# Fixed numbers of products on zeros in TensorE's waits of a two-layer hybrid encoder

## Chip, cores and metric

One core of one Trainium2 chip runs the whole kernel. The metric is the device time of one execution in microseconds (us), lower is better; the runs shown before are three, with a median of 1752.06 us (1746.76 to 1752.73).

## What is computed

The reference is a bidirectional encoder of two layers on 256 tokens of 1024 features, all in fp32. Cut to what matters here:

```python
for i in range(2):
    proj = rmsnorm(h, norm_mix[i]) @ w_in[i]
    # two head groups (4 GLA heads, 4 HGRN2 heads), a chunkwise scan in each direction
    y = concat(gated_head_norm(bidir_gla(...)), gated_head_norm(bidir_gla(...)))
    h = h + y @ w_out[i]
    v = rmsnorm(h, norm_ffn[i])
    h = h + (swiglu(v) if i == 0 else moe_swiglu(v))      # the second: top 2 of 8 experts
    h = h + (p[i] @ w_ple_proj[i]) * sigmoid(rmsnorm(h, norm_ple[i]) @ w_ple_gate[i])
out = rmsnorm(h, norm_final)
```

## The kernel before

Each engine has its own program, written out by hand, and waits on semaphores; the order of the work is the order of these programs. Weights (1 MB each) come through a ring of 6 slots that SP fills. ScalarE makes the high half of a slot (`high`, L941), VectorE the low half (`low`, L1343), into a split ring of 3, and TensorE multiplies each pair of operands with three fp32r products (`three`, L542 to L544). A unit of weights is 48 products of 256 columns in the projections.

**Entry.** SP loads `h` and nine small tensors. TensorE waits for the small ones (`small_in`), transposes one of them (L597), then the 8 feature blocks of `h` (`turn_h`, L561). ScalarE and VectorE scale these into XH and XL and split the first weights; `project` then runs 19 pieces, each into a bank of PSUM, of which the last are gv 0, gv 1, hv 0, hv 1.

**Scan** (`scan`, L630). Six units: 0 and 1 hold two GLA heads each (64 rows per head), 2 to 5 one HGRN2 head each (128 rows). For a unit VectorE makes differences of the decay sums (`difference`, L1427 to L1440) and the diagonal factors (L1448, L1450), ScalarE exponentials, GpSimd products of them with q and k. Then TensorE makes the scores group by group (`scores`, L639): 8 score groups in units 0 and 1, 4 in the others, 32 in all, each of 8 instructions (part 0) or 6 (part 1), in four banks that are used in turn. VectorE masks each group (`mask`, L1547) and adds up the first parts (`add_up`, L1555). TensorE multiplies the sums with v (`weighted`, L652) two groups behind the scores. In between its masks VectorE makes the differences of later units: those of units 1 and 2 in the loop of unit 0, of unit u + 2 in the loop of unit u, up to 3. Before its first group TensorE waits for the eviction of hv 0 and hv 1 (L1477). The scores of group n wait for mask n - 4.

**Mixing chain** (`mix_out`). Gated head outputs (VectorE, L1533) are transposed on TensorE (L553), scaled into XH and XL (L953, L1373), and multiplied with four tiles of `w_out`; the sums go back to `h`, which is transposed for the next norm.

**Routing** (`route`, layer 1). Router products, a transpose of the logits (L748) after VectorE's copy (L1651), softmax and top 2 on VectorE and ScalarE, rank products (L754 to L758) after `rt_mask` (L1672), then `gather(0)` (L767) after the pick matrices (L1727). VectorE makes the table of jobs (`further_jobs`) ahead of `gather_low` (L1734). TensorE reads the number of jobs from that table and runs the expert jobs; job 0 waits for the first half of the gathered low parts.

**Last job's end** (`last_job_end`). The last hidden block is transposed (L777), split by ScalarE and VectorE (L1739), and multiplied with the last two units of down weights; then come the scatter, the last projections and the last norm.

ZB is a tile of zeros of one row and 512 columns; four products on it (L699) clear four banks ahead of the dense layer:

```python
        ZB = sb("ZB", [1, 512], BF16)
...
                for b in range(4):
                    mm(psum[b][:, :], ZB[0:1, 0:P], ZB[0:1, :], start=True, stop=False, skip_group_check=True)
```

Of the kernel before, what the change touches and what calls it, by code (L numbers as in the profile page):

```python
# [7 lines left out]
BF16 = mybir.dt.bfloat16  # L8
# [6 lines left out]
P = 128  # L15
# [169 lines left out]
def trunk_kernel(nc, x, p, w_in, gla_wg2, gla_bg, hg_lb_logits, gla_onorm, hg_onorm, w_out, norm_mix,  # L185
# [3 lines left out]
    with ctx:  # L189
        def sb(name, shape, dt=F32):  # L190
            return ctx.enter_context(nc.sbuf_tensor(name, shape, dt))
# [55 lines left out]
        RB = sb("RB", [P, T])  # L247
        WARM = sb("WARM", [P, 2])
        HST = sb("HST", [P, 4, 16])
        ZB = sb("ZB", [1, 512], BF16)  # L250
        RT = sb("RT", [P, 24, 16])
        IDX = sb("IDX", [P, NT, 8], U32)
        JC = sb("JC", [P, NJMAX + 1, 4])
# [32 lines left out]
        zeroed = sem("zeroed")  # L286
# [119 lines left out]
        def _(sp):  # L406
# [37 lines left out]
            for n, u in enumerate(UNITS):  # L444
                load(n, source(u))
                if n == 0:
                    for L in range(DEPTH):
                        sp.dma_start(PIN[:, L, :, :], p[L, 0].rearrange("(t p) d -> p t d", p=P)).then_inc(p_in, 16)
                if n == RING - 1:
                    sp.dma_start(CST[:, 0:O_ID], consts[:, 0:O_ID]).then_inc(masks_in, 16)  # L450
                    sp.wait_ge(zeroed, 1)
                    for L in range(DEPTH):
                        for d in range(2):
                            sp.dma_start(WG2[RANK * d:RANK * (d + 1), L, d, :], gla_wg2[L, d]).then_inc(wg2_in, 16)
# [67 lines left out]
        def data(eng, name):  # L522

            _, engine, n = number[name]
            if engine == "h":
                eng.wait_ge(h_piece, H_PIECE[name])
            else:
                eng.wait_ge(emptied[engine], n)
# [3 lines left out]
        def _(pe):  # L532
            mm = nc.tensor.matmul
# [16 lines left out]
            def transposes(bank, src):  # L550
                for kk in range(2):
                    for t in range(NT):
                        last = nc.tensor.transpose(bank[:, kk * T + t * P:kk * T + (t + 1) * P], src(kk, t), ident)  # L553
                last.then_inc(filled, 1)
# [30 lines left out]
            def tokens(bank, w, act, kt=KD, at=slice(0, FG), arrival=None):  # L585
# [7 lines left out]
                                 parts(w, ALL, k, at), k == 0 and (t == 0 or arrival is None), k == kt - 1)  # L593
                return last

            pe.wait_ge(small_in, 16 * NSMALL)
            nc.tensor.transpose(psum[7][:, 0:NROW], RV[:, :], ident[0:NROW, 0:NROW]).then_inc(filled, 1)  # L597

# [29 lines left out]
                                transposes(psum[1 + layer], lambda kk, t: PIN[:, layer, t, kk * P:(kk + 1) * P])  # L628

            def scan(L):  # L630
                data(pe, ("hv", 0, L))
                data(pe, ("hv", 1, L))

                def scores(g, ins):
                    n = L * NGROUP + g
                    if n >= 4:
                        pe.wait_ge(masked, n - 3)
                    for c, (k_ap, q_ap) in enumerate(ins):
                        last = mm(psum[4 + n % 4][:, c * P:(c + 1) * P], k_ap, q_ap, start=True, stop=True)  # L639
                    last.then_inc(score_full, 1)  # L640

                def weighted(g):
                    (_, _, _, head), t, part = [x for unit in SCORES for x in unit][g]
                    n = L * NGROUP + g
                    if part:
                        pe.wait_ge(masked, n + 1)
                    else:
                        pe.wait_ge(summed, L * SUMS[-1] + SUMS[g])
                    sources = [[t, t], [t, t, 1 - t]][part]
                    o = head_output(head, t)  # L650
                    for c, s in enumerate(sources):
                        last = mm(o, masked_scores(L, n)[:, c * P:(c + 1) * P], V[:, s, head * P:(head + 1) * P],  # L652
                                  start=(part == 0 and c == 0), stop=(part == 1 and c == 2),
                                  skip_group_check=True)
                    last.then_inc(av_done, 1)

                g = 0
                for u in range(6):
                    xb, n = decayed(L, u), L * 6 + u
                    pe.wait_ge(diag_ready, 2 * n + 2)  # L660
                    pe.wait_ge(decayed_ready, 10 * n + 4)
                    for (_, p0, kd, head), t, i in SCORES[u]:
                        dims, at = slice(p0, p0 + kd), slice(t * P, (t + 1) * P)

                        cross = 1 - t


                        groups = [[(xb[dims, 1, d, at], xb[dims, 0, d, at]) for d in range(2)] +
                                  [(xb[dims, s, 0, at], xb[dims, s, 1, at]) for s in (2, 3)],
                                  [(xb[dims, 4, 0, at], xb[dims, 4, 1, at]),  # L670
                                   (xb[dims, 6, 0, at], xb[dims, 5, 1, at]),
                                   (xb[dims, 7, cross, 0:P], xb[dims, 7, cross, P:2 * P])]]
                        if i == 1:
                            pe.wait_ge(decayed_ready, 10 * n + 10)
                        scores(g, groups[i])
                        for taken in TAKEN[g]:
                            weighted(taken)
                        g += 1
                for taken in TAKEN[NGROUP]:
                    weighted(taken)  # L680

            def mix_out(L):
                for b in range(4):
                    pe.wait_ge(y_ready, 3 * L + max(b, 1))
                    transposes(psum[4 + b], lambda kk, t: hn[:, t, (2 * b + kk) * P:(2 * b + kk + 1) * P])
                for n in range(4):
                    tokens(psum[n], cols(split(U0[("out", L, n)])), (XH, XL),
                           arrival=("yT", L) if n == 0 else None).then_inc(filled, 1)
                    if n:
                        data(pe, ("mix", L, n - 1))  # L690
                        turn_h(n - 1, 4 + n - 1)
                data(pe, ("mix", L, 3))
                turn_h(3, 7)
# [43 lines left out]
            def route():  # L737
                for k in range(KD):
                    if k % 2 == 0:
                        data(pe, ("normT", 4, k // 2))  # L740
                    if k == 0:
                        pe.wait_ge(router_ready, 1)
                    last = three(psum[4][0:NE, 0:T], parts((WRH, WRL), ALL, k), [UH[:, k, :], UL[:, k, :]],
                                 k == 0, k == KD - 1)
                last.then_inc(filled, 1)
                data(pe, "logitsT")
                for t in range(NT):
                    last = nc.tensor.transpose(psum[4][:, t * NE:(t + 1) * NE], GLT[0:NE, t * P:(t + 1) * P],  # L748
                                               ident[0:NE, 0:NE])
                last.then_inc(filled, 1)  # L750
                bank = psum[5]
                pe.wait_ge(rt_mask, 1)
                m = RT[:, 8, :]
                mm(bank[:, 0:8], tri, m[:, 0:8], start=True, stop=True)  # L754
                mm(bank[:, 8:16], ones, m[:, 0:8], start=True, stop=False)
                mm(bank[:, 8:16], tri, m[:, 8:16], start=False, stop=True)
                mm(bank[:, 16:24], ones, m[:, 0:8], start=True, stop=False)
                mm(bank[:, 16:24], ones, m[:, 8:16], start=False, stop=True).then_inc(filled, 1)  # L758
# [101 lines left out]
            def last_job_end(nj):  # L860
                pe.wait_ge(gathered, 2 * nj + 2)
                turn(CHUNKS, 4 * nj)
                down([-2, -1], 4 * nj, PER_JOB * nj, CHUNKS)

            def last_scatter(nj):
# [34 lines left out]
            pe.wait_ge(x_in, 16)  # L900
            for b in range(4):
                turn_h(b, b)
            for L in range(DEPTH):
                project(L)
                scan(L)
                mix_out(L)
                if L == 0:
                    dense()
                    ple(0, U0[("pp", 0)], 0)
                else:  # L910
                    route()
                    gather(0)
                    pe.wait_ge(table_ready, 1)
                    nj = NE + nc.tensor.value_load(JT[0:1, 15:16], min_val=0, max_val=NJMAX - NE)
                    job(0, first=True)
                    with pe.Fori(1, nj) as j:
                        job(j)
                    ple(1, UE, PER_JOB * nj, nj)
# [406 lines left out]
        def _(dve):  # L1325
# [29 lines left out]
                    last.then_inc(scale_ready, 1)  # L1355

            nc.vector.memset(WARM[:, :], 0.0)
            nc.vector.memset(WG2[:, :, :, :], 0.0).then_inc(zeroed, 1)
            nc.vector.memset(ZB[:, :], 0.0)
            nc.vector.memset(JF[:, :], 0.0)  # L1360
            nc.vector.memset(JC[:, :, :], 0.0)
            link(nc.vector.memset(EF[:, :, :, :], 1.0))
# [577 lines left out]
```

## Time and profile before

| | |
|---|---|
| median of three runs | 1752.06 us (1746.76 to 1752.73) |
| the profiled execution, its own time | 1752.28 us |
| its span, first to last instruction | 1750.6 us |
| mean granted TensorE clock | 0.955 |
| TensorE busy | 95% |
| VectorE, ScalarE, GpSimd busy | 79%, 62%, 7% |

The span is the time from the first to the last instruction of the profiled execution, and what the run takes beside it is launch and end. A busy share is an average over stages with different limits. PEclk is the granted clock of TensorE as a share of 2.4 GHz: 1.00 is 2.4 GHz, 0.50 is 1.2 GHz, and a value in between is a mean over a stretch with both. Ends of matmuls are modelled, so durations of single ones overlap; starts give the rate. Line numbers (L639) are those of the kernel before.

### The profile page before, as it was taken

What the parts mean: (1) busy time and instruction counts of PE and PEld (TensorE: products, weight loads), DVE (VectorE), ACT (ScalarE), POOL (GpSimd) and SP (SyncE); (2) the same over time, 40 slices, a digit from 0 to 9 for tenths busy, and PEclk for the clock granted to TensorE, in tenths of its full rate; (3) what the DMA queues carried; (4) which work ended last, traced back from release to release, by engine and by line L of the source; (5) the groups of instructions that cost most, each with busy time, mean ns of one, the idle gap of its engine ahead of it and who ended that gap; (6) DMA issues with size and microseconds to landing.
All of it is one profiled execution on the core that took longest, in us unless ns stands there. A gap on an engine that the chain in (4) does not pass through costs nothing.

```text
span 1750.6 us, 24703 instructions
## 1 busy us (share of the span) xinstructions
PE 1657.1 (95%) x9365; PEld 1462.1 (84%) x9365; DVE 1375.9 (79%) x1310; ACT 1083.6 (62%) x1104; POOL 126.5 (7%) x160
## 2 busy tenths in 40 slices
PE   7979799999999787899999999999999999999987
PEld 6978699999999677788888888888888888888877
DVE  5587865555647977788898898998998988988975
ACT  5553544343745435577777777777777777777765
POOL 0027400000000860000000000000000000000000
PEclk9995899999999689799999999999999999999999
DMA  9530056656465004499999999999999999999970
GB/s 322 170 121 1 1 168 195 191 190 190 135 183 167 1 1 145 174 383 336 380 355 345 374 362 342 375 357 343 369 367 344 359 358 360 358 338 370 365 280 25
DMA packets 180915, 446.43 MB, mean 255 GB/s; under 512 B 8044, under 2 KB 82424, under 8 KB 180856
## 3 DMA queue, kind: packets, MB, share of 16 engines
q1 hardware_dynamic: 180856, 445.61, 71.6%
q8 instruction: 41, 0.67, 0.2%
q14 instruction: 18, 0.15, 0.0%
HBM read 444.54 MB, written 1.05 MB: 255 GB/s over the span
## 4 chain that ended last, share of the span: by engine, by line
PE 62%; DVE 3%; issue 1%; ACT 1%; DVEq 0%; ACTq 0%
PE bank L542 18%; PE bank L544 18%; PE bank L543 18%; PE bank L767 2%; PE bank L777 1%; PE bank L652 1%; PE bank L639 1%; ACT W L941 1%; DVE X L1547 0%; DVE X L1427 0%; DVE X L1440 0%; PE bank L796 0%; PE bank L797 0%; DVE W L1343 0%; DVE X L1450 0%
## 5 line engine op out<-in xcount | busy, mean ns | idle before, releaser
L1343 DVE TENSOR_TENSOR W<-ring,W 128x2048 fp32r<-128x2048 f32 x421 | 963.3, 2290 | 259.3 <-ACT W L941 257.6
L941 ACT ACTIVATE W<-ring 128x2048 fp32r<-128x2048 f32 x421 | 806.4, 1917 | 347.2 <-PE bank L544 346.8
L542 PE MATMUL bank<-W,VH 128*128 128x512 f32 x896 | 352.2, 393 | 0.5 <-DVE W L1343 0.5
L544 PE MATMUL bank<-W,VL 128*128 128x512 f32 x896 | 349.5, 390 | 0.0
L543 PE MATMUL bank<-W,VH 128*128 128x512 f32 x896 | 349.2, 390 | 0.0
L542 PE MATMUL bank<-W,HH 128*128 128x512 f32 x536 | 211.1, 394 | 4.6 <-DVE HL L1739 4.6
L544 PE MATMUL bank<-W,HL 128*128 128x512 f32 x536 | 209.5, 391 | 0.0
L543 PE MATMUL bank<-W,HH 128*128 128x512 f32 x536 | 209.5, 391 | 0.0
L544 PEld LDWEIGHTS bank<-W,VL 128*128 128x128 f32 x896 | 168.5, 188 | 35.4
L542 PEld LDWEIGHTS bank<-W,VH 128*128 128x128 f32 x896 | 168.7, 188 | 35.1 <-issue 0.9
L543 PEld LDWEIGHTS bank<-W,VH 128*128 128x128 f32 x896 | 168.6, 188 | 33.9
L542 PE MATMUL bank<-W,XH 128*128 128x256 f32 x448 | 130.7, 292 | 10.2 <-DVE W L1343 5.3
L544 PE MATMUL bank<-W,XL 128*128 128x256 f32 x448 | 129.3, 289 | 0.0
L543 PE MATMUL bank<-W,XH 128*128 128x256 f32 x448 | 129.3, 289 | 0.0
L542 PEld LDWEIGHTS bank<-W,HH 128*128 128x128 f32 x536 | 101.2, 189 | 25.1 <-DVE W L1343 4.8
L544 PEld LDWEIGHTS bank<-W,HL 128*128 128x128 f32 x536 | 101.1, 189 | 21.5
L543 PEld LDWEIGHTS bank<-W,HH 128*128 128x128 f32 x536 | 101.3, 189 | 20.3
L639 PE MATMUL bank<-X 64*128 64x128 f32 (+1 forms) x448 | 87.3, 362 | 18.7 <-DVE V L1477 16.9
L542 PE MATMUL bank<-UH,W 128*128 128x256 f32 x352 | 99.7, 283 | 0.0
L544 PE MATMUL bank<-UH,W 128*128 128x256 f32 x352 | 99.6, 283 | 0.0
L543 PE MATMUL bank<-UL,W 128*128 128x256 f32 x352 | 99.6, 283 | 0.0
L542 PEld LDWEIGHTS bank<-W,XH 128*128 128x128 f32 x448 | 88.8, 198 | 11.8 <-DVE W L1343 10.4
(251 smaller groups left out, 2301.2 us busy)
## 6 DMA issues: line engine op xcount, KB each, us to landing
ring<-in_w_exp_gate_dram SPq DMA_DIRECT2D x112, 1024.0 KB, 5.6
ring<-in_w_exp_up_dram SPq DMA_DIRECT2D x112, 1024.0 KB, 5.4
ring<-in_w_exp_down_dram SPq DMA_DIRECT2D x112, 1024.0 KB, 5.3
ring<-in_w_in_dram SPq DMA_DIRECT2D x34, 1024.0 KB, 5.7
ring<-in_w_dense_gate_dram SPq DMA_DIRECT2D x11, 1024.0 KB, 5.4
ring<-in_w_dense_up_dram SPq DMA_DIRECT2D x11, 1024.0 KB, 5.3
ring<-in_w_dense_down_dram SPq DMA_DIRECT2D x11, 1024.0 KB, 5.0
ring<-in_w_out_dram SPq DMA_DIRECT2D x8, 1024.0 KB, 6.0
```

Source lines behind the costliest of these rows:

```text
L542: mm(out, left[0], right[0], start=start, stop=False, skip_group_check=True)
L543: mm(out, left[0], right[1], start=False, stop=False, skip_group_check=True)
L544: return mm(out, left[1], right[0], start=False, stop=stop, skip_group_check=True)
L639: last = mm(psum[4 + n % 4][:, c * P:(c + 1) * P], k_ap, q_ap, start=True, stop=True)
L652: last = mm(o, masked_scores(L, n)[:, c * P:(c + 1) * P], V[:, s, head * P:(head + 1) * P], start=(part == 0 and c == 0), stop=(part == 1 ...
L767: last = mm(psum[2 + k // 4][:, (k % 4) * P:(k % 4 + 1) * P], part[:, t, k * P:(k + 1) * P], PICK[:, t, :], start=(t == 0 and part is NH), ...
L777: last = nc.tensor.transpose(psum[2 + m // 4][:, (m % 4) * P:(m % 4 + 1) * P], HS[:, m // 4, (m % 4) * P:(m % 4 + 1) * P], ident)
L941: fn(W[:, n % SPLIT_RING, 0, :], ring[:, n % RING, :], ACT.Copy).then_inc(high_ready, 1)
L1343: tt(W[:, s, 1, :], ring[:, n % RING, :], W[:, s, 0, :].bitcast(F32), ALU.subtract).then_inc(split_ready, 1)
```

## The change

A function `turn_over(bank, count)` issues `count` products of ZB with itself (128 x 128 by 128 x 512, bf16) into one bank of PSUM, which nobody reads. ZB gets 128 rows, its memset comes ahead of that of WG2 and counts on the semaphore `zeroed`, on which TensorE then waits once and SP waits for 2. The calls stand after the entry's transposes (18), ahead of the scan (30, behind a new wait for gv 0), after each score group of units 0 and 1 (2) and of units 2 and 3 (1), in the mixing chain ahead of the first (4) and the last (6) transposes and ahead of the first tile (9), in the routing after the router products (16), after the logits' transposes (12) and ahead of the first gather (10), and in the last job's end behind the transposes (16). In all that is 250 products, each with its load of weights. Nothing else is moved.

```diff
-        ZB = sb("ZB", [1, 512], BF16)
+        ZB = sb("ZB", [P, 512], BF16)
...
-                    sp.wait_ge(zeroed, 1)
+                    sp.wait_ge(zeroed, 2)
...
+            def turn_over(bank, count):
+
+                for _ in range(count):
+                    mm(psum[bank][:, :], ZB[:, 0:P], ZB[:, :], start=True, stop=True, skip_group_check=True)
+
+            pe.wait_ge(zeroed, 1)
             pe.wait_ge(small_in, 16 * NSMALL)
...
             def scan(L):
+                data(pe, ("gv", 0, L))
+                turn_over(3, 30)
                 data(pe, ("hv", 0, L))
                 data(pe, ("hv", 1, L))
...
                         scores(g, groups[i])
+                        if u < 4:
+                            turn_over(3, 2 if u < 2 else 1)
                         for taken in TAKEN[g]:
                             weighted(taken)
...
             def mix_out(L):
                 for b in range(4):
+                    turn_over(7, (4, 0, 0, 6)[b])
                     pe.wait_ge(y_ready, 3 * L + max(b, 1))
                     transposes(psum[4 + b], lambda kk, t: hn[:, t, (2 * b + kk) * P:(2 * b + kk + 1) * P])
+                turn_over(3, 9)
...
                 last.then_inc(filled, 1)
+                turn_over(7, 16)
                 data(pe, "logitsT")
...
                 bank = psum[5]
+                turn_over(7, 12)
                 pe.wait_ge(rt_mask, 1)
...
                 turn(CHUNKS, 4 * nj)
+                turn_over(7, 16)
                 down([-2, -1], 4 * nj, PER_JOB * nj, CHUNKS)
...
             for b in range(4):
                 turn_h(b, b)
+            turn_over(6, 18)
...
                     route()
+                    turn_over(7, 10)
                     gather(0)
...
             nc.vector.memset(WARM[:, :], 0.0)
+            nc.vector.memset(ZB[:, :], 0.0).then_inc(zeroed, 1)
             nc.vector.memset(WG2[:, :, :, :], 0.0).then_inc(zeroed, 1)
-            nc.vector.memset(ZB[:, :], 0.0)
```

## Rows read from the trace of the kernel before

**Rows 1.** The page's second part: granted TensorE clock in 40 slices, in tenths.

```profile
PEclk9995899999999689799999999999999999999999
```

**Rows 2.** The page's fourth part: the chain that ended last, shares by engine.

```profile
PE 62%; DVE 3%; issue 1%; ACT 1%; DVEq 0%; ACTq 0%
```

**Rows 3.** Stretches: length, busy us (count) of five engines, PEclk, DMA share, GB/s.

```profile
124.01:178.61 54.60, 48.67 (x202) 43.92 (x203) 41.79 (x65) 15.22 (x38) 37.58 (x49) 0.50 0.00 1
598.46:605.28 6.82, 5.27 (x40) 4.59 (x39) 6.30 (x9) 2.69 (x7) 5.87 (x8) 1.00 0.00 0
```

**Rows 4.** TensorE's waits in the whole span: us in total, times, longest.

```profile
PE bank L639 <- DVE V L1477: 16.9, 2, 8.4
...
PE bank L542 <- DVE W L1343: 10.4, 7, 4.9
PE bank L597 <- DMA WR<-in_w_router_dram: 8.2, 1, 8.2
PE bank L542 <- DVE XL L1373: 4.8, 2, 2.4
PE bank L553 <- DVE hn L1533: 4.8, 4, 1.4
PE bank L542 <- DVE HL L1739: 4.6, 1, 4.6
PE bank L748 <- DVE GLT L1651: 4.2, 1, 4.2
PE bank L754 <- DVE RT L1672: 3.3, 1, 3.3
...
PE bank L767 <- DVE PICK L1727: 2.8, 1, 2.8
```

**Rows 5.** The stretch of the expert jobs.

```profile
717.93:1697.54 979.61, 977.02 (x4555) 814.44 (x4553) 870.41 (x583) 722.77 (x533) 0.00 (x0) 1.00 0.96 355
```

**Rows 6.** TensorE's groups by line: the products on ZB (busy us, mean ns).

```profile
L699 PE MATMUL bank<-ZB 1*128 1x512 bf16 x4 | 1.0, 376 | 0.0
```

**Rows 7.** Stretches at the entry, in both mixing chains, at the last down products.

```profile
16.63:21.60 4.97, 4.97 (x23) 4.97 (x24) 3.89 (x6) 4.94 (x10) 0.00 (x0) 0.50 1.10 348
...
218.32:222.99 4.67, 4.67 (x22) 4.67 (x23) 4.67 (x8) 0.25 (x1) 0.00 (x0) 0.50 0.74 228
223.00:226.39 3.39, 3.39 (x30) 3.39 (x30) 1.92 (x1) 0.00 (x0) 0.00 (x0) 1.00 0.68 209
...
665.67:670.13 4.46, 4.46 (x25) 4.46 (x26) 4.46 (x8) 0.26 (x1) 0.00 (x0) 0.62 0.71 235
...
1699.99:1704.37 4.38, 4.38 (x10) 3.50 (x11) 0.00 (x0) 0.00 (x0) 0.00 (x0) 0.50 0.00 0
```

**Rows 8.** Chain at two gathers: start us, us, what.

```profile
708.49 7.06 PE bank L767 x32
...
818.53 3.52 PE bank L767 x32
```

**Rows 9.** VectorE's timeline (start us, us, instruction): `gather_low` of job 0.

```profile
713.66 1.13 DVE L1734 SCALAR_TENSOR_TENSOR VL<-bank,RC,VH 128x128 fp32r<-128x128 f32 x4
```

**Rows 10.** Chain in the second scan: score groups at half and at full clock.

```profile
617.07 2.00 PE bank L639 x8
...
627.25 0.89 PE bank L639 x8
```

**Rows 11.** Stretches of the scans: first to 17th mask, and unit 1 alone.

```profile
130.48:176.47 45.99, 44.38 (x184) 39.60 (x184) 35.61 (x56) 13.57 (x33) 31.16 (x39) 0.50 0.00 1
580.81:625.12 44.31, 40.06 (x184) 35.73 (x184) 36.10 (x56) 13.57 (x33) 31.41 (x39) 0.58 0.00 1
...
153.01:176.47 23.46, 23.46 (x94) 20.55 (x94) 14.82 (x25) 5.19 (x12) 13.96 (x19) 0.50 0.00 1
```

**Rows 12.** Timeline: a wait of TensorE in scan 2; VectorE's fifth mask, scan 1.

```profile
606.38 0.58 PE L652 MATMUL bank<-V,X 128*128 128x128 f32 x1 [2.65 <-DVE X L1555]
...
139.82 0.54 DVE L1547 TENSOR_TENSOR X<-bank,CST 128x384 f32<-128x384 f32 x1
```

**Rows 13.** VectorE's timeline: the memset of ZB.

```profile
1.94 0.27 DVE L1359 MEMSET ZB<- 1x256 uint32 x1
```

## The prediction

> **What bounds the kernel now.** I read the page first, then the granted clock by stretches, TensorE's waits, and the chain by line. In the page's clock row every slice is at 9 but the fourth and fifth and some from the fourteenth to the seventeenth, the two scans and what follows the second [rows 1]; the chain that ended last lies on TensorE for 62% [rows 2]. Time is therefore saved wherever TensorE works at 1.2 GHz instead of 2.4. The reader should see where that is: the first scan runs at 0.50 for 54.6 us on end, the second one gets 2.4 GHz back for 6.8 us only [rows 3]. Each fall follows a wait of TensorE: the entry, the scan's start, the mixing chain, the routing and the last job are the long waits [rows 4]. Outside of them the clock stays at 1.00 through all expert jobs [rows 5], where the change puts no product.
>
> The sum is made against the profiled execution: 1752.28 us, its span of 1750.6 and 1.7 around it, 0.2 above the median of 1752.06.
>
> **What one zero product costs.** The four products on ZB that stand here already (one row of weights, 512 columns) took 1.0 us with a mean of 376 ns [rows 6]: starts (1.0 - 0.376)/3 = 0.21 us apart. At half clock 512 columns took 4.38/10 = 0.43 us in the last job [rows 7], so 0.21 and 0.43 are the two prices; I take them for 128 rows too. The Trainium skill (TensorE: Matmul & The Clock Gate, Part 2, Back-to-back issue gap) has 131 ns as the sustained spacing for 512 columns. By that, 30 products would cover 3.9 us of the scan's wait, both scans would start at half clock, and the sum would end 2.2 us later; the trace's 0.21 decides against it.
>
> **Entry** (18 products after the first transposes). The wait is 4.9 us [rows 4], 18 x 0.21 = 3.8 fit in. Now the first 23 projection products take 4.97 us at 0.50; at 1.00 thirty took 3.39, 0.113 each [rows 7], so 23 would take 2.6: **-2.3 us**. Bounds: all 18 at half clock cost 7.7, 2.8 more than the wait, so +2.8 to -2.3. I take the gain, because transposes keep TensorE at work from 8.2 us until the products begin. The gain is kept as long as the split weights are early enough: this wait aside, TensorE waits for one only six times in the whole kernel, 10.4 - 4.9 = 5.5 us together [rows 4].
>
> **Mixing chain** (4, 6 and 9 products per layer). The waits are 2.4 us for y over two waits of up to 1.4 and 2.4 for the split of yT, per layer [rows 4]; 4, 6 and 9 products take 0.8, 1.3 and 1.9. They fit, at 2.4 GHz. Gain: 22 products of the first output tile took 4.67 us at half, at 0.113 they take 2.5: -2.2 us in layer 0. In layer 1, 25 took 4.46 with the clock at 0.62; at 0.113, 2.8: -1.6. Together **-3.8**. If the clock is not kept, 19 products cost 8.2 against 4.8 of wait: +3.4 per layer is the other end.
>
> **Routing** (16, 12, 10). Waits of 4.2, 3.3 and 2.8 us [rows 4] against 3.4, 2.5 and 2.1. The gather that follows took 7.06 us at half clock and 3.52 at full in a later job [rows 8], but what is late next is VectorE: the low halves of the gathered rows begin at 713.66 and take 1.13, because the job table stands ahead of them [rows 9]. TensorE can start job 0 at about 714.8 rather than after the gather's end at 715.55; and in the new wait before that, after the gather, no zero product stands, so the clock may be lost again. I take **-0.6** (bounds: +6 with 38 products at half, 16.3 against 10.3 of waits; -3.5, the whole gather).
>
> **Last job's end** (16 products before the last down products). Wait 4.6 us [rows 4], 16 x 0.21 = 3.4. The first 10 down products took 4.38 us at half [rows 7]; at 0.21 they take 2.1: **-2.3**. What follows (y, scatter, the last projections) hangs on the down products and moves with them. At half clock 6.9 against 4.6: +2.3.
>
> **Scans.** Here lie most zero products: 30 before each, 2 after each of 16 score groups of the first two units (head pairs of 64 rows), 1 after each of 8 groups of the next two: 70 per layer. The 30 take 6.4 us of a wait of 8.4 [rows 4]. They cost nothing at full clock; 12.8, so +4.4, at half. If they keep the clock, the first group of 8 score products ends earlier: 8 took 2.00 at half and 0.89 at full [rows 10], so -1.1 per layer, **-2.2**.
>
> Inside, from VectorE's first mask to that of the third unit, layer 0 took 45.99 us with VectorE busy for 35.61, layer 1 44.31 with 36.10 [rows 11]. VectorE's own work is the floor, so full clock throughout could give 10.4 and 8.2 at most. Layer 1 shows the rate as well: 6.8 us of full clock [rows 3] made it 1.7 us shorter than layer 0, 0.25 us per us; 46 x 0.25 = 11.5 fits the floor. Will the clock hold? TensorE runs ahead of VectorE: with the clock at full, 32 + 12 score instructions at about 0.11, 12 zero products and one weighted sum end near 136.5, and the sums need the fifth mask, which stands at 139.82 now [rows 12], some 138.7 then. That leaves a wait of about 2.2 us, and a wait of 2.65 us cost layer 1 its clock [rows 3, 12]. I therefore take half of the stretch at full clock: 23 x 0.25 = 5.8 in layer 0, (23 - 6.8) x 0.25 = 4.0 in layer 1, **-9.8**. Against that stand zero products at half clock where TensorE is the limit. In the second unit it has no idle time at all (23.46 of 23.46, [rows 11]); of its 16 products I take half at half clock and half of these ahead of work that VectorE waits for: 4 x 0.43 = 1.7 per layer, **+3.4**. From the third unit on, VectorE and GpSimd limit; nothing is counted.
>
> **Small edits.** ZB's memset, now on 128 rows instead of one, moved ahead of that of WG2, and SP's wait for 2 instead of 1: on one row it took 0.27 us and ended at 2.2 [rows 13], TensorE waits for a DMA until 8.2 [rows 4], and SP reaches its wait behind six weight loads. Nothing; 0.3 if that cover were gone. The new wait for gv ends before the last projection, and the waits for hv that stand behind it come anyway.
>
> **Sum.** -2.3 - 3.8 - 0.6 - 2.3 - 2.2 - 9.8 + 3.4 = -17.6; 1752.3 - 17.6 = 1734.7, so 1735.
>
> **Rivals.**
> 1. The clock holds through both scans: VectorE's idle time of 10.4 + 8.2 goes altogether, with 2.2 for the starts: 1752.3 - 9.0 - 20.8 = 1722. For it: the products after each group shorten every wait. Against it: the wait of 2.2 us above. Chance 0.27.
> 2. The scans give nothing on balance or a little less, as zero products eat what the clock gives; only the other places gain, 9 less up to 5: 1748. Chance 0.18.
> 3. **Slower, by zero products in the second unit's path.** If the clock falls in the first unit and does not come back, 32 products of 0.43 stand between the score groups: 6.9 in the second unit, where TensorE has no slack, and 5 or so in the first, where it idles 1.6. That is +12 per scan, 24 in all; less 9 elsewhere, 1767. It decides from the point where the scans lose 18. For it: TensorE kept at work through units of 64 rows did not get the clock back for 50 us [rows 3]. Against it: zero products have 128 rows, and the clock came back at once with the third unit's 128-row products. Chance 0.09.
> 4. The change doesn't do what it says: products on zeros do not hold the clock. Then every product costs 0.43: scans 24, their starts 8.8, mixing 6.8, routing 6, the end 2.3, the entry 2.8: about 1800. Against it: the gathers multiply by PICK, which is nearly all zeros, for 3.5 us each [rows 8], and no gather lowered the clock [rows 5]. Chance 0.04.
>
> **How the numbers follow.** The forecast, 1735, has 0.42 (its own range 1728 to 1745). A change of 0.5%, 8.8 us, is about what a measurement of this kernel tells from none: bounds 1743 and 1761. Faster: 0.27 and 0.40 of the forecast, 0.67. Same: 0.02 of the forecast and case 2, 0.20. Slower: cases 3 and 4, 0.13. The range leaves out cases 3 and 4 and the outer edge of 1 and 2: 1720 to 1757.
>
> **What would show it.** Granted clock 1.00 from 11 us until the first scan, at the first score product, in the mixing chain and at the last down products; L542's first 48 products in 5.5 us; first masks 1.1 us closer to hv's eviction; VectorE's idle time before the third unit's mask below 8 us per layer instead of 10.4 and 8.2; one or two falls of the clock left inside each scan; the gather at 3.5 us with a wait behind it. The prediction is wrong if the scan stretches stay at 44 to 46 us (case 2), if the second unit grows past 23.5 us (case 3), or if the clock falls while zero products run (case 4).

## The result, and the profile after

The changed kernel takes 1743.08 us (median of 11 runs, 1738.82 to 1750.81) against 1751.32 before (11 runs, 1746.65 to 1753.92): the ratio is 0.9957, with a 95% interval of 0.9942 to 0.9971. It is faster by 0.43%, some 8 us, where 17 were forecast. The profiled execution took 1744.47 against 1752.28, so 7.8 less.

The granted clock by slices, as in [rows 1]:

```profile
PEclk9997999999999789999999999999999999999999
```

Entry and mixing chain are at 9 now. A 7 is left in the fourth slice and a 7 and an 8 about the fourteenth: inside the scans. TensorE's waits in the whole span, as in [rows 4] (`scores` is L647 now, `weighted` L660, the masks L1564, the sums L1572, hv's eviction L1494):

```profile
PE bank L660 <- DVE X L1572: 16.4, 14, 2.7
...
PE bank L542 <- DVE W L1360: 5.9, 7, 1.7
PE bank L647 <- DVE V L1494: 4.0, 2, 2.0
PE bank L542 <- DVE VL L1751: 2.6, 1, 2.6
...
PE bank L781 <- DVE PICK L1744: 1.7, 1, 1.7
...
PE bank L542 <- DVE HL L1756: 1.1, 1, 1.1
```

The waits that got products are covered for the most part (10.4 is 5.9, 4.6 is 1.1, 2.8 is 1.7). Two matter below: 2.0 us ahead of each scan, which 30 products left of 8.4, and a new one of 2.6 us after the first gather. The stretches that answer to [rows 3, 7, 11]:

```profile
16.57:22.00 5.43, 5.43 (x45) 5.43 (x46) 3.98 (x6) 5.26 (x10) 0.00 (x0) 1.00 1.10 347
126.12:127.36 1.24, 1.24 (x9) 1.05 (x10) 0.00 (x1) 0.00 (x0) 1.09 (x3) 1.00 0.00 0
127.36:153.65 26.29, 26.29 (x114) 19.43 (x112) 18.86 (x33) 8.38 (x21) 16.39 (x23) 0.61 0.00 1
128.69:149.20 20.51, 20.51 (x75) 14.95 (x74) 14.66 (x26) 7.04 (x17) 12.98 (x17) 0.50 0.00 1
153.65:171.40 17.75, 15.31 (x104) 12.01 (x103) 14.59 (x24) 5.19 (x12) 13.98 (x19) 1.00 0.00 1
211.96:216.50 4.54, 4.54 (x38) 4.54 (x39) 4.54 (x8) 0.26 (x1) 0.00 (x0) 1.00 0.77 235
571.53:596.51 24.98, 24.98 (x115) 18.36 (x114) 19.09 (x32) 8.38 (x21) 16.33 (x23) 0.66 0.00 1
572.42:589.50 17.08, 17.08 (x63) 12.28 (x62) 12.94 (x23) 6.32 (x15) 10.78 (x15) 0.50 0.00 0
596.51:620.57 24.06, 21.40 (x102) 16.94 (x102) 14.81 (x24) 5.19 (x12) 13.97 (x19) 0.72 0.00 0
661.26:666.00 4.74, 4.74 (x39) 4.74 (x40) 4.74 (x8) 0.26 (x1) 0.00 (x0) 1.00 0.68 225
...
708.95:712.37 3.42, 3.42 (x9) 2.68 (x10) 0.88 (x4) 0.00 (x0) 0.00 (x0) 0.50 0.00 0
1694.23:1699.74 5.51, 5.51 (x24) 4.59 (x25) 0.41 (x1) 1.92 (x1) 0.00 (x0) 1.00 0.00 0
```

The entry's, both mixing chains' and the last down products run at 1.00. Each scan starts at 1.00 too (126.12), but 2.6 and 2.1 us after its first score the clock falls, for 20.5 and 17.1 us. The **first unit** (mask 1 to mask 9, 127.36 on and 571.53 on) grew from 22.53 and 21.13 us to 26.29 and 24.98, with TensorE busy throughout. The **second unit** (mask 9 to mask 17) fell from 23.46 to 17.75 in layer 0 and grew from 23.18 to 24.06 in layer 1. TensorE's groups of the first unit in layer 0, and what VectorE waited for in it:

```profile
L599 PE MATMUL bank<-ZB 128*128 128x512 bf16 x18 | 8.0, 542 | 0.0
```

```profile
DVE X L1564 <- PE bank L660: 6.1, 3, 2.3
DVE X L1564 <- PE bank L647: 2.5, 3, 1.3
```

Eighteen zero products (one pair beside each score group, and the first of the next unit) hold TensorE for 8.0 us, and VectorE's masks wait for the score and weighted products behind them.

The profiled executions' difference by stage, against the sum of the prediction (a stage's change is what it adds to the lead of the changed kernel):

| stage | predicted | measured |
|---|---|---|
| entry, up to the first score | -2.3 | -2.2 |
| scan starts, both | -2.2 | -1.8 |
| first units, layers 0, 1 | 0 | +3.8, +3.9 |
| second units, layers 0, 1 | -4.1, -2.3 (all inside) | -5.7, +0.9 |
| rest of the scans | 0 | -1.3, +0.1 |
| mixing chains | -3.8 | -2.05, -1.5 |
| routing up to job 0; the jobs | -0.6; 0 | -0.6; +0.75 |
| last job's end | -2.3 | -2.1 |
| sum | -17.6 | -7.8 |

Outside the scans the forecast held within half a microsecond a term, but for the jobs. The scans were to give 8.6 and gave 0.2: 4.15 in layer 0, and 3.96 lost in layer 1. That is the balance of one execution; the eleven runs spread over 12 us.

### The profile page after: what moved, and what is told of

It is laid out like the page before. It is cut to its first block, busy times and chain, and to the rows that moved or that the text cites. A ratio compares the mean times of both kernels' runs of the same rounds, so it can differ in the third digit from the quotient of the medians.

```text
span 1742.9 us, 25204 instructions
## 1 busy us (share of the span) xinstructions
PE 1685.7 (97%) x9615; PEld 1455.2 (83%) x9615; DVE 1371.4 (79%) x1310; ACT 1083.6 (62%) x1104; POOL 123.3 (7%) x160
## 4 chain that ended last, share of the span: by engine, by line
PE 62%; DVE 3%; issue 1%; ACT 1%; DVEq 0%; ACTq 0%
PE bank L542 18%; PE bank L544 18%; PE bank L543 18%; PE bank L781 2%; PE bank L647 1%; PE bank L791 1%; PE bank L660 1%; PE bank L599 1%; ACT W L958 1%; PE bank L810 0%; PE bank L811 0%; DVE X L1444 0%; DVE X L1564 0%; DVE W L1360 0%; DVE X L1467 0%
## 5 line engine op out<-in xcount | busy, mean ns | idle before, releaser
L544 PEld LDWEIGHTS bank<-W,VL 128*128 128x128 f32 x896 | 168.6, 188 | 35.6
L542 PE MATMUL bank<-W,XH 128*128 128x256 f32 x448 | 127.9, 285 | 1.7 <-DVE XL L1390 1.0
L543 PE MATMUL bank<-W,XH 128*128 128x256 f32 x448 | 126.7, 283 | 0.0
L542 PEld LDWEIGHTS bank<-W,XH 128*128 128x128 f32 x448 | 85.9, 192 | 4.2 <-DVE W L1360 2.7
L543 PEld LDWEIGHTS bank<-W,XH 128*128 128x128 f32 x448 | 85.9, 192 | 0.0
```

The lines of the kernel that those rows point to most:

```text
L542: mm(out, left[0], right[0], start=start, stop=False, skip_group_check=True)
L543: mm(out, left[0], right[1], start=False, stop=False, skip_group_check=True)
L544: return mm(out, left[1], right[0], start=False, stop=stop, skip_group_check=True)
```

## The experiments

The theory at the start (T): in the first unit the zero products stand at half clock in TensorE's own path; the clock falls for the wait of 2.0 us left ahead of the scan; the second unit is where the clock gains. First, each part alone: without the products inside, with the second unit's alone, with 40 ahead of each scan, and with none in or ahead of the scans.

```diff
 # e1_none_inside
-if u < 4:
-    turn_over(3, 2 if u < 2 else 1)
 # e2_second_unit_only
-if u < 4:
-    turn_over(3, 2 if u < 2 else 1)
+if u == 1:
+    turn_over(3, 2)
 # e3_forty_before
-turn_over(3, 30)
+turn_over(3, 40)
 # e5_outside_only: the lines of e1, and
-turn_over(3, 30)
```

> The 40 zero products per layer after score groups are left out, the 30 ahead of each scan stay. Theory T (in the first unit they run at half clock in TensorE's own path, about 1 us for each pair, 8 times per scan, and what they give back is only the second unit's clock): from first mask to mask 9 each layer comes back from 26.3 and 25.0 us to about 22.5 and 21.1, the second unit is again about 23.4 in both (it was 17.8 and 24.1 with the products), so first mask to mask 17 is 44.5 to 46 in both layers, layer 0 slower by some 2 us and layer 1 faster by some 4 than the changed kernel; in total about 1741, within 3 of the changed kernel's 1743. Rival R1 (the products inside are what gains in the scans): the second unit loses its 5.7 us and the first gets nothing back: 1747 to 1750. Rival R2 (first units grew for another reason, as a later phase of the clock): first units stay at 25 to 26 us without the products.

> Of the products after score groups only the 2 of each group of the second unit stay. Theory T: the first unit (mask 1 to mask 9) is short again, 22.5 and 21.1 us; the second unit either gets the clock (17.8) or pays 8 times about 1 us at half clock ahead of VectorE's masks (24 to 27), so first mask to mask 17 is 40 to 49, total 1735 to 1748. Rival R1 (the first unit's products are what brings the clock back by the second unit): the second unit shows 0.50 throughout and takes 24 us or more in both layers, total above 1743.

> 40 zero products ahead of each scan in place of 30; 30 left a wait of 2.0 us for hv, and 10 more at 0.21 us cover it. Theory T (the clock falls because of that last wait, and the zero products then run at half): the first 12 score groups run at full clock, the clock falls later or not before the first unit's sums, the zero products beside them cost 0.6 instead of 1.0 us a pair, and the first units go from 26.3 and 25.0 us to 22 or less: 4 to 8 us faster in all, 1735 to 1739. Rival R3 (scores of 64 rows and their waits for masks lower the clock whatever stood ahead of them): the fall comes within 5 us of the first score all the same, first units stay at 25 to 26, total 1742 to 1744.

> No zero product in or ahead of the scans; those of the entry, the mixing chain, the routing and the last job's end stay. Theory T: the places outside give what the two traces show for them, 2.2 + 3.5 + 0.1 + 2.1 = 7.9 us, and the scans are as before (first mask to mask 17 46.0 and 44.3, first score group 2.0 us): total about 7.9 below the kernel before, 1743.5, so the 140 products of the two scans are worth nothing. Rival R1 (scans gain and the other places less): total 1747 or more.

Measured, the two units from masks of the profiled run (layer 0, layer 1; one execution each), with the median and the ratio to the kernel before. Each ratio is to runs of the kernel before on the same chip at the same time, whose medians went from 1750.64 to 1752.60, so a microsecond or two between medians taken on different chips says little:

| | first unit | second unit | median us | ratio, 95% interval |
|---|---|---|---|---|
| before | 22.53, 21.13 | 23.46, 23.18 | 1751.32 | |
| changed | 26.29, 24.98 | 17.75, 24.06 | 1743.08 | 0.9957 (0.9942 to 0.9971) |
| e1, none inside | 21.16, 22.54 | 23.17, 23.48 | 1744.18 | 0.9957 (0.9945 to 0.9969) |
| e2, second unit only | 22.55, 22.55 | 17.74, 22.17 | 1739.89 | 0.9942 (0.9922 to 0.9961) |
| e3, 40 ahead | 21.16, 21.15 | 22.67, 25.86 | 1744.86 | 0.9958 (0.9946 to 0.9971) |
| e5, outside only | 21.14, 21.14 | 23.17, 23.18 | 1745.48 | 0.9967 (0.9955 to 0.9978) |

What follows. Without its products the first unit is back at 21.2 to 22.5: its growth was theirs (R2 falls). e1 lost layer 0's second unit, as R1 said, but got the first unit back, so the total stands. In e2 one second unit had the clock (17.74) and the other only in part (22.17), with no product in either first unit. e5 is 2.4 us above the changed kernel, with intervals that overlap: the scans' 140 products were worth next to nothing. e3 split the theory. Three stretches of its first scan, and the second unit of its second:

```profile
127.50:148.66 21.16, 17.65 (x113) 12.52 (x112) 20.89 (x33) 8.38 (x21) 16.99 (x22) 1.00 0.00 1
148.66:153.10 4.44, 3.15 (x21) 2.15 (x20) 4.44 (x8) 2.27 (x5) 4.30 (x6) 1.00 0.00 0
...
153.10:166.80 13.70, 13.70 (x51) 11.04 (x52) 9.12 (x14) 2.93 (x8) 11.05 (x15) 0.50 0.00 1
595.50:621.36 25.86, 24.57 (x104) 19.49 (x104) 15.26 (x24) 5.19 (x12) 15.25 (x20) 0.60 0.00 1
```

With the wait covered, the whole first unit ran at 1.00 and its products cost nothing, so R3 falls. But it took 21.16, the same as e5's at 0.59: VectorE is busy for 20.9 of it here and for 20.7 there. And the clock fell in both second units instead, at 153.10 and 600.2, where the products then stand at half: 25.86 in layer 1 (last row) against 23.18 with none. So the expected 4 to 8 us did not come: e3's total missed. The fall at 153.10 comes with the end of this wait (TensorE's waits in that scan):

```profile
PE bank L660 <- DVE X L1564: 3.5, 3, 1.4
PE bank L660 <- DVE X L1572: 1.3, 1, 1.3
```

Next: what a product has to be, more of them, and the waits filled.

```diff
 # e4_ones: a tile ON of ones beside ZB
-mm(psum[bank][:, :], ZB[:, 0:P], ZB[:, :], ...)
+mm(psum[bank][:, :], ON[:, 0:P], ON[:, :], ...)
 # e6_five_first_unit
-turn_over(3, 2 if u < 2 else 1)
+turn_over(3, (5, 2, 1, 1)[u])
 # e7_one_row
+mm(psum[bank][:, :], ZB[0:1, 0:P], ZB[0:1, :], ...)
 # e8_waits_filled
-turn_over(3, 30)
+turn_over(3, 40)
-turn_over(3, 2 if u < 2 else 1)
+turn_over(3, {5: 6, 6: 5, 7: 5, 10: 6, 12: 7}.get(g, 2 if u < 2 else 1))
 gather(0)
+turn_over(7, 11)
```

> The changed kernel with its added products on a tile of ones in place of the zero tile. Theory T (what a product multiplies does not matter for the clock; it falls at the 2.0 us wait ahead of the scan and for want of work after it): the same as the changed kernel, clock at 0.50 within 3 us of the first score in both layers, first units (mask 1 to mask 9) 25 to 26.3 us, total 1740 to 1746. Rival R4 (zeros count less than other data): the clock holds at the scan's start, first units 21.2 us in both layers, total 1735 or less.

> 5 zero products after each score group of the first unit in place of 2; 30 ahead of the scan as in the changed kernel. Theory T: the clock falls at the scan's start as before, and 3 more products of 0.43 to 0.5 us stand in TensorE's path 8 times until the clock comes back: the first units grow from 26.3 and 25.0 by 5 to 12 us, to 31 or more; the clock comes back no later than in the changed kernel; total 1750 to 1762. Rival R5 (two are too few to hold the clock, five hold it): no fall at the scan's start, first units 22 us or less, total 1738 or less.

> All added products on one row of the zero tile in place of 128 (the same 512 columns). Theory T (the columns' time keeps TensorE at work, rows do not matter): granted clock and stages as in the changed kernel, first scores at full clock, mixing chain at 1.00, total 1740 to 1746. Rival R6 (one row does not hold the clock): every added product runs at half, the entry and the last down products are back at 0.50, the scans' starts cost 4 us each, total above 1760.

> 40 zero products ahead of each scan as in the run with 40, and more of them where TensorE waited there: 6, 5 and 5 in place of 2 after the sixth, seventh and eighth group (waits of 1.4, 1.2 and 0.9 us), 6 and 7 after the eleventh and thirteenth (waits of 1.3 and 1.5); and 11 products after the first gather, ahead of job 0 (wait of 2.6 us). Theory T (with these waits covered the clock holds through both first units and both second units, and where it holds VectorE sets the pace): first units 21.2, second units 17.8, in both layers, so first mask to mask 17 is 38.9 against 46.0 and 44.3; with 0.9 per start 14.3 in the scans, and 7.9 outside: 1730, less up to 1.5 for job 0. Rival R7 (work of 64 rows lowers the clock whether or not there are waits): it falls in the first or second unit all the same, and the products added there cost 0.43 each: 1742 or more.

| | first unit | second unit | median us | ratio, 95% interval |
|---|---|---|---|---|
| e4, ones | 21.17, 26.26 | 22.69, 17.75 | 1743.49 | 0.9960 (0.9942 to 0.9978) |
| e6, five | 22.62, 22.64 | 20.66, 17.76 | 1743.97 | 0.9947 (0.9928 to 0.9967) |
| e7, one row | 28.44, 30.43 | 25.57, 31.51 | 1789.96 | 1.0223 (1.0196 to 1.0250) |
| e8, waits filled | 21.15, 21.15 | 18.23, 18.23 | 1731.89 | 0.9879 (0.9859 to 0.9900) |

Ones changed nothing in the total, and show something else: the same 2.0 us of wait lowered the clock in one scan and not in the other. T's "in both layers" was wrong. e6 went against T: in the profiled run no first unit lost the clock, and five products a group made TensorE the limit of that unit at 22.6 rather than cost 31. Its other runs reached up to 1746, so five do not settle it. With one row the mechanism of the prediction's case 4 came: 1790, where it had 1800. Four stretches of e7's first scan, from its first product ahead of it:

```profile
119.92:124.50 4.58, 4.58 (x23) 2.00 (x23) 4.58 (x7) 3.40 (x9) 4.50 (x6) 1.00 0.00 0
124.50:128.43 3.93, 3.93 (x10) 1.13 (x8) 3.81 (x5) 0.63 (x1) 3.93 (x4) 0.50 0.00 0
128.43:130.61 2.18, 2.18 (x10) 1.91 (x10) 0.00 (x0) 0.00 (x0) 1.83 (x5) 0.50 0.00 0
130.61:159.05 28.44, 28.44 (x109) 19.41 (x108) 16.52 (x32) 8.38 (x21) 15.44 (x20) 0.57 0.00 1
```

TensorE is busy without a break, and the clock falls at 124.50 in the middle of its own zero products. e8 did what the change set out to do: clock at 1.00 through both first and second units, and job 0 without its fall (from its start to the second gather 101.86 us, 103.49 in the changed kernel, 103.02 before). Then, what of e8 is needed, and 64 rows:

```diff
 # e9_thirty_and_fills: e8 with
-turn_over(3, 40)
+turn_over(3, 30)
 # e10_first_unit_bare: e8 with
+turn_over(3, {10: 6, 12: 7}.get(g, (0, 2, 1, 1)[u]))
 # e11_third_fourth: e8 with
+turn_over(3, {5: 6, 6: 5, 7: 5, 10: 6, 12: 7, 18: 5, 22: 10, 23: 5}.get(g, 2 if u < 2 else 1))
 # e12_half_rows: the changed kernel with
+mm(psum[bank][:, :], ZB[0:64, 0:P], ZB[0:64, :], ...)
 # e13_second_fills: e3 with
+turn_over(3, {10: 6, 12: 7}.get(g, 2 if u < 2 else 1))
```

> The run with the waits filled (1731.9), but with 30 zero products ahead of each scan, so that 2.0 us of wait are left there. Theory T2 (that wait lets the clock fall in some scans and not in others; in the run on ones it fell in one of two; and zero products in TensorE's path bring it back sooner the denser they stand): where it falls, the first unit is 22.6 to 28 us in place of 21.2; second units stay at 18.2 to 20.7; total 1732 to 1740. Rival (40 in place of 30 are what carries the gain): both first units at 25 us or more, total 1741 or more.

> The run with the waits filled, with no zero product in the first unit (40 ahead, 2 a group and 6 and 7 in the second unit, 11 after the first gather). Theory T2 (the first unit is paced by VectorE at either clock, 21.15 us, so its products gain only what they carry over into the second unit): first units 21.2 to 22.6; second units 17.8 to 18.3 where the clock comes back by their start, up to 24 where it does not; total 1732 to 1741. Rival (the first unit's products are needed to have the clock in the second unit): second units 22 to 24 in both layers, total 1742 or more.

> The run with the waits filled, and waits of the third and fourth unit filled too: 5, 10 and 5 in place of 1 after the groups ahead of waits of 1.2, 2.7 and 1.1 us. Theory T2: the falls at 186 and 623 us go, the stretch from mask 25 to the scan's end in layer 0 goes from 13.1 to 11.9, all else as there: 1730 to 1732. Rival (from the third unit on VectorE and GpSimd set the pace, the fall costs nothing, and 17 more products are in the way): 1733 or more.

> All added products of the changed kernel on 64 rows of the zero tile in place of 128 (on one row: clock at half, 1790). Theory T3 (the rows in use count for the clock, and the first two units' scores of 64 rows do not hold it): as with one row, added products at half in most places, first units above 26 us, total 1765 to 1795. Rival (one row is a special case, 64 rows do as well as 128): total 1740 to 1750, mixing chain and scan starts at full clock.

> The run with 40 ahead of each scan, and only the two waits of the second unit filled (6 and 7 in place of 2); the first unit keeps its pairs, and nothing is added after the first gather. If the 1.3 us wait in the second unit is what lowered the clock in both scans of the run with 40: no fall within the second unit, second units 18.2 us in both layers in place of 22.7 and 25.9, first units 21.2, total 1744.9 - 4.4 - 7.6 = 1733, within 2. If the waits of the first unit (1.4, 1.2 and 0.9 us), still open here, lowered it: it falls by the second unit's start again, second units 22 us or more, total 1741 or more.

| | first unit | second unit | median us (range) | ratio, 95% interval |
|---|---|---|---|---|
| e9, 30 and fills | 27.40, 21.17 | 17.75, 18.22 | 1737.74 (1735.69 to 1748.48) | 0.9940 (0.9919 to 0.9962) |
| e10, first unit bare | 22.53, 22.53 | 22.48, 22.63 | 1744.27 (1738.79 to 1744.54) | 0.9943 (0.9927 to 0.9959) |
| e11, units 3, 4 too | 21.16, 21.15 | 18.23, 18.23 | 1728.83 (1728.47 to 1730.15) | 0.9869 (0.9854 to 0.9884) |
| e12, 64 rows | 21.31, 21.30 | 22.81, 21.82 | 1743.23 (1735.64 to 1744.99) | 0.9935 (0.9913 to 0.9957) |
| e13, 40, unit 2 filled | 21.15, 21.15 | 18.23, 18.23 | 1730.62 (1730.36 to 1733.16) | 0.9893 (0.9876 to 0.9910) |

e13 differs from e3 only in nine more products in two waits of each second unit:

```profile
127.67:148.82 21.15, 17.33 (x111) 12.52 (x112) 20.88 (x33) 8.40 (x21) 16.98 (x22) 1.00 0.00 1
148.82:167.05 18.23, 17.13 (x111) 12.96 (x113) 15.07 (x25) 5.21 (x12) 15.28 (x20) 1.00 0.01 2
567.50:588.65 21.15, 17.34 (x111) 12.51 (x112) 20.88 (x32) 8.41 (x21) 16.98 (x22) 1.00 0.00 1
588.65:606.88 18.23, 17.13 (x111) 12.98 (x113) 15.07 (x24) 5.21 (x12) 15.28 (x20) 1.00 0.00 1
```

No fall in the first two units of either scan (one of 3.4 us is left in each scan's fourth unit), and 14.2 us less, where 12 were expected. In e3 the 1.3 us wait is the one that the fall came with, and with it filled the clock holds; the first unit's waits of up to 1.4 us, still open here, did not lower it. e9 differs from e8 only in the ten products fewer ahead: one of its two scans lost the clock at its start. Of the profiled runs with products on 128 rows in the first unit, the changed kernel, e4, e6 and e9 (30 ahead) lost it there in 4 of 8 scans, e3, e8, e11 and e13 (40 ahead) in none of 8. e10 differs from e8 only in the first unit's products, and both second units are back above 22 us; its first scan:

```profile
127.56:136.10 8.54, 4.48 (x40) 3.97 (x38) 8.54 (x16) 3.82 (x10) 5.32 (x8) 1.00 0.00 0
136.10:150.09 13.99, 12.58 (x51) 11.23 (x52) 12.24 (x19) 4.56 (x11) 12.50 (x15) 0.50 0.00 1
150.09:172.57 22.48, 22.48 (x118) 16.61 (x117) 14.40 (x24) 5.19 (x12) 13.33 (x19) 0.78 0.01 1
```

The fall comes within a wait of 4.8 us for a mask; with a pair after each group the longest wait there is 1.4. So with 40 ahead the first unit's pairs are worth 1.4 us in their own unit (22.53 against 21.15) and carry the clock into the next. Without them that is left open: in e2 the clock was back at the second unit's start in one scan of two. In e10 the rival held, and T2's total of 1732 to 1741 did not. e11 shortened e8's fall of 6.8 us in layer 0 to 3.4 (mask 25 to the scan's end 12.00 us, 13.07 in e8) and removed that in layer 1: the fastest version, 23.2 us below the kernel before, its four runs within 1.7 us. Against e8 and e13 the intervals touch. With 64 rows entry and mixing chain kept the clock, and both scan starts (first score group 2.16 and 2.13 us, [rows 10] at half) and the routing (0.50 from 691.96 to 712.44) lost it: neither the one nor the other side of that expectation. The total was that of 128 rows.

## Where the prediction was wrong

**What held.** Entry, mixing chain, job 0's start and last job's end came as priced: waits covered at 0.21 a product, and the product streams behind them at full clock. In the changed kernel the 30 ahead of the first scan take 6.65 us with the last one's 0.38, so 0.216 apart. The Trainium skill (TensorE: Matmul & The Clock Gate, Part 2, Back-to-back issue gap) has 131 ns as the sustained spacing of 512 columns and, for one alone, 512 / 2.4 + 2.5 = 216 ns; this stream agrees with the second.

**The step that failed: the term inside the scans, -9.8 + 3.4.** Forecast at -6.4, the first two units of both layers came to +2.8. By its own signs the prediction was wrong there: the stretch to the 17th mask took 44.05 and 49.04 us, and layer 1's second unit grew past 23.5. In sum the scans came to rival 2, zero products eating what the clock gave. That 1743 lies inside 1728 to 1745 bears out none of this term, which had three parts, each off.

1. *Where zero products cost.* It counted none in the first unit. At half clock they cost 3.8 and 3.9 us there in the changed kernel; with none (e1, e2, e5) or at full clock (e3, e13) the unit is at 21.1 to 22.6. That is rival 3's mechanism, in the first unit; its larger part, the second unit, gave +0.9 in layer 1 and a gain in layer 0.
2. *Where the clock falls.* It put the fall at a wait of 2.2 us after the first groups. The pairs that it costed kept that wait to 1.4, and the clock held there (e3). What lowered it were the 2.0 us that its own numbers left ahead of the scan (8.4 - 6.4), which it did not price, and a wait of 1.3 us in the second unit. Both are shown by runs that differ only in the products that fill them (e8 and e9, e3 and e13). Why the 2.0 us lower it in one scan and not in the next, and why 1.4 us in the first unit never did, stays open.
3. *What full clock is worth.* 0.25 us per us, with VectorE's busy time of 35.6 as the floor [rows 11]. At full clock throughout, e13's stretch from mask 1 to mask 17 takes 39.4 us, not 35.6, and from 45.99 and 44.31 that is 6.6 and 4.9: 0.14 per us over 46, and 0.13 over the 37.5 that layer 1 ran at half. A mean rate hides where it lies. From mask 1 to 7 and from 9 to 13 VectorE is never idle, at half clock (17.01 of 17.01 and 11.51 of 11.51 us, before, layer 0) or at full (17.01 of 17.01 and 11.99 of 11.99, e13). The gain is in the other two stretches, mask 7 to 9 and 13 to 17, in which TensorE is never idle at half clock; first before, then in e13:

```profile
147.49:153.01 5.52, 5.52 (x25) 5.07 (x25) 3.77 (x7) 1.33 (x4) 4.17 (x5) 0.50 0.00 0
164.52:176.47 11.95, 11.95 (x50) 10.61 (x50) 3.31 (x8) 0.63 (x1) 4.22 (x7) 0.50 0.00 1
```

```profile
144.68:148.82 4.14, 3.54 (x25) 2.88 (x26) 3.87 (x8) 1.34 (x4) 3.33 (x5) 1.00 0.00 0
160.81:167.05 6.24, 6.19 (x44) 5.30 (x45) 3.08 (x8) 0.63 (x1) 4.24 (x7) 1.00 0.02 5
```

They gain 1.4 and 5.7 us. VectorE is busy for only 3.08 of the 6.24 us left at the end, so the floor of its busy time is not reached there; what holds that stretch at full clock no run separates. The rate of 0.25 came from two stretches to the 17th mask whose difference, 1.7, was for 1.4 the difference of their first units. These come out as 22.5 or 21.1 at one and the same mean clock: in e1 the unit of 21.16 us (0.60) had the clock back ahead of mask 8, that of 22.54 (0.61) did not. Rival 1's 1722 rested on the same floor.

**Routing.** Job 0 did start 0.6 us earlier, and the wait behind the gather, which the prediction named, cost the clock for 3.4 us: +0.5 in job 0. Eleven products there bring back 1.6 (e8).

## What to carry to other kernels

Cover a wait whole or count the fall: 30 products on a wait that takes 40, and pairs that leave 1.3 us open, turned work that was free at 2.4 GHz into work in the path at 1.2. Before pricing a faster clock for a stretch, split it and see which engine is never idle in each part: of 46 us here, full clock shortened 17.5 to 10.4, and gave nothing where VectorE was busy throughout. And look at the spread: with the last waits filled the time repeats within 1.7 us, where the half-covered version spreads over 12.

The Trainium skill (TensorE: Matmul & The Clock Gate, Part 1, HAM oscillation) tells of a kernel in which a wait for DMA in every tile, some 3 to 5 us long, makes each tile start at the lower clock. The trace agrees on the fall and not on the length of the wait: in layer 0 of e3 1.3 us of wait had 13.7 us at 0.50 behind it.

## What was not expected of the hardware

Zero products on fewer rows did not hold the clock as those on 128 did. On one row of zeros the clock fell while products of the same 512 columns ran without a break (1.00 until 124.50, 0.50 after, in e7), and the kernel took 1790 us; on 64 rows it held at the entry and in the mixing chain and was lost at both scan starts and in the routing; on 128 rows it held through all 30 and 40. Ones in place of zeros, on 128 rows, made no difference in the median: 1743.49 against 1743.08.
